# Head sums of the q and k norms: four fp32 quarter products per pair of tiles, against two fp32r products per tile of split squares

## The chip, the core and the metric

One core of a Trainium2 chip runs the whole program. The metric is the device time of one execution in microseconds, the median of several runs. The profile shown is of one execution, taken by the hardware profiler. PE is TensorE's matmul, PEld its weight load, DVE is VectorE, ACT ScalarE, POOL GpSimd, SP the engine that issues most DMAs.

## The reference

Two transformer blocks in a row on one sequence of 512 tokens of width 1024, fp32. What matters here is the norm of the heads in the first block:

```python
def rms_norm(x, g):
    xf = x.astype(jnp.float32)
    r = lax.rsqrt(jnp.mean(xf * xf, axis=-1, keepdims=True) + RMS_EPS)
    return (xf * r).astype(x.dtype) * g
...
dq = rms_norm(dq.reshape(B, T, DIFF_HEADS, 2, DIFF_QK_DIM)..., diff_q_norm_g[layer])
dk = rms_norm(dk.reshape(B, T, DIFF_HEADS, 2, DIFF_QK_DIM)..., diff_k_norm_g[layer])
nq = rms_norm(nq.reshape(B, T, NSA_KV_HEADS, NSA_GROUP, NSA_HEAD_DIM)..., nsa_q_norm_g[layer])
k_slc = rms_norm(nkv[2], nsa_k_norm_g[layer, 1])
k_win = rms_norm(nkv[4], nsa_k_norm_g[layer, 2])
```

Each head has 64 features, and every q and k of a head is divided by the root of the mean of its 64 squares. After that come differential attention (diff), compressed and selected attention (nsa), an output projection, and the second block (index top-k attention, a convolution, gates, a feed-forward layer).

## The kernel before, in words

The kernel is one program for the five engines, written instruction by instruction with semaphores. A planner at its top (lines 175 to 690) walks once through the whole computation and appends steps to one list, `plan`; each engine's block then runs through this list and emits its own part of every step. So the order on each engine is the plan's order, and an engine never passes over a step for which it waits. `tick` advances a counter after each piece of a projection; `later(n, ...)` puts a step n ticks behind.

**Projections.** A weight matrix is loaded in units of 256 columns (`raw`), split by ScalarE into a rounded fp32r part `w_hi` (line 1092) and by GpSimd into the rest `w_lo` (line 1030); activations are split the same way (`h_hi`, `h_lo`). A product then is three fp32r matmuls, hi x hi, lo x hi and hi x lo (line 1864), and a tile of 128 features x 512 tokens is 24 such matmuls over 8 pieces of the contraction, in two groups of 12. Tiles rotate over four PSUM banks. The units of the first block come in the order q of diff (first half), the input of the compression, k of diff (first half), q and k of diff (second halves), q of nsa (two units), k of nsa, then v and gates.

**Head norms.** Seven of these units hold q or k: dq, dk, dq, dk, nq, nq and nsa's k (kind `kd`). Each has two tiles of two heads, and they are called pair 1 to pair 7 below. For a tile, ScalarE squares the PSUM bank into `scratch(t)`, a slot of the tensor `L` (lines 1119 to 1123); of the pair's second tile the two halves of 64 rows change places. VectorE waits for the square and copies the bank out, times the gain (line 1401). One tick after the unit's last group, `sums` (lines 1895 to 1906) waits for the second square and multiplies the four halves by 64x64 blocks of ones / 64 in fp32, into four quarters of two banks:

```python
for n, t in enumerate(pair):
    for half in range(2):
        rows = slice(DH * half, DH * half + DH)
        o = DH * (half ^ n)
        ins = mm(bank[banks[half]][o:o + DH, :], ones[rows, rows], scratch(t)[rows, :], start=True, stop=True)
```

One tick later ScalarE takes the roots, two instructions of 64 rows for each tile (lines 1155 and 1156); two ticks after the sums VectorE takes the reciprocals of both tiles (line 1460) and GpSimd multiplies (line 1040). On VectorE these two reciprocals can stand between the evacuations of a later pair's first and second tile. The tick between a unit's end and its sums is a group of 12 matmuls, except for pairs 2 and 4: there it is the first half of the fp32 product of the compression's hidden layer (line 2028), and the second half follows the sums. VectorE prepares the input of that product with additions over strided windows (line 1436).

**Memory.** `L` is a ring of seven 512-column slots (scratch of the norms, later logits), `PT` three slots for transposed probabilities; at the start PT also holds small vectors and a one-hot table. GpSimd clears part of PT early (line 1052).

Of the kernel before, what the change touches and what calls it, by code (L numbers as in the profile page):

```python
# [111 lines left out]
def build(nc, a, out):  # L112
# [129 lines left out]
    def evacuated(t):  # L242

        if t.kind in NORM:
            ax_slot(t)
            t.x_in = upto("aux_in")
            t.ve = upto("ve_evac")
            left[t.bank] = [("ve_evac", t.ve)]
        elif t.kind in AUX_COPY:
            ax_slot(t)  # L250
            t.x_in = upto("aux_in")
            left[t.bank] = [("aux_in", t.x_in)]
        elif t.kind in ("cmp", "kik", "z", "nz"):
            t.norms, t.auxes = count["norm_done"], count["aux_done"]
            t.sc = upto("sc_evac") if t.kind in ("z", "nz") else None
            t.ve = upto("ve_evac")
            left[t.bank] = [("ve_evac", t.ve)]
        elif t.kind == "hidden":
            t.hid = upto("hid_done", 2)
            left[6] = left[7] = [("hid_done", t.hid)]  # L260
        elif t.kind == "residual":
            t.res = upto("res_done")
            left[t.bank] = [("res_done", t.res)]
            emit("evacuate", t=t)
            emit("row", nth=norms_so_far[0], half=t.idx[0], i=t.idx[1], res=t.res)
            return
        elif t.kind in ("branch_a", "branch_b"):
            t.branch = upto("branch_done")
            left[t.bank] = [("branch_done", t.branch)]
        else:  # L270
            t.sc = upto("sc_evac")
            left[t.bank] = [("sc_evac", t.sc)]
        emit("evacuate", t=t)

    def aux(t):
# [4 lines left out]
        left[t.aux_bank] = [("aux_copied", t.copied)]  # L280
        emit("aux", t=t)

    def sums(pair):

        banks = [take(AUXB[0]) for _ in pair]
        done = upto("aux_done")
        for t in pair:
            t.aux, t.root = done, upto("aux_root")
        for b, _ in banks:
            left[b] = [("aux_root", pair[1].root)]  # L290
        emit("sums", pair=pair, banks=[b for b, _ in banks], waits=[w for _, waits in banks for w in waits])
        later(1, lambda: emit("roots", pair=pair, banks=[b for b, _ in banks]))
# [401 lines left out]
    with ctx:  # L694
# [17 lines left out]
        xres = sb("xres", [P, NT, D])  # L712
        zs = sb("zs", [P, NT, D])
        pool = sb("pool", [P, 16384])
        L = sb("L", [P, LRING, T])
        PT = sb("PT", [P, PRING, T])
        st = sb("st", [P, 304])
        hid = sb("hid", [P, 2, 2, 2 * NCMP])
        kc = sb("kc", [P, 2 * NCMP])
        kc_t = sb("kc_t", [P, 2 * NCMP])  # L720
# [132 lines left out]
        squares, base_done, roots, xn_done = sem("squares"), sem("base_done"), sem("roots"), sem("xn_done")  # L853
        h_hi_done, h_lo_done = sem("h_hi_done"), sem("h_lo_done")

        aux_in, aux_done, aux_root, aux_copied = sem("aux_in"), sem("aux_done"), sem("aux_root"), sem("aux_copied")
        recip_done, norm_done, kd_done = sem("recip_done"), sem("norm_done"), sem("kd_done")

# [162 lines left out]
        def _(pool_e):  # L1021
# [22 lines left out]
            for kind, e in plan:  # L1044
                if kind == "split" and e["u"].lo_by == "lo_done":
                    split_lo(e["u"])
                    if e["u"] is dv_u[-1]:
                        finish(nk_u.tiles[1])
                if kind == "small_arrays":

                    pool_e.wait_ge(rows_done, 2)
                    nc.gpsimd.memset(PT[:, 0:2, 3 * P:T], 0.0).then_inc(zero_done, 1)
                    pool_e.dma_start(bias_dram, bias_row[:, 0:BIASW]).then_inc(scratch_in, 16)
                if kind == "finish" and e["t"] is not nk_u.tiles[1]:
                    finish(e["t"])
                if kind == "attended" and e["which"] == "nsa":
                    last = jobs["nsa"][-1]
                    pool_e.wait_ge(scratch_in, 16)
                    pool_e.wait_ge(s_done, last.r + 2)
                    pool_e.wait_ge(pv_done, last.n + 1)  # L1060
                    pool_e.dma_start(bh, bass.AP(bias_dram.tensor, 0, [[1, P], [BIASW, DSA_HEADS], [1, T]]))\
                          .then_inc(bias_in, 16)
                if kind == "ffn":
                    n0 = e["n"]

                    def ffn_lo(n, value):
                        pool_e.wait_ge(hi_done, value)
                        for o in range(0, ND * 256, PIECE):
                            cols = slice(o, o + PIECE)
                            nc.gpsimd.tensor_tensor(w_lo[:, n % 2, cols], raw[:, n % 2, cols],  # L1070
                                                    w_hi[:, n % 2, cols].bitcast(F32), ALU.subtract).then_inc(lo_done, 1)

                    with pool_e.Fori(0, FFN_STEPS) as f:
                        ffn_lo(n0 + 1, f * 2 + order[n0 + 1].hi_end)
                        ffn_lo(n0, f * 2 + order[n0 + 2].hi_end)
# [3 lines left out]
        def _(sc):  # L1079
# [22 lines left out]
            def evacuate(t):  # L1102
# [12 lines left out]
                if kind in NORM + AUX_COPY:  # L1115
                    if t.x_in == 1:
                        sc.wait_ge(setup_done, 1)
                    wait_free(sc, t.ax_waits)
                    if kind in NORM and idx % 2:
                        act_fn(scratch(t)[0:DH, :], src[DH:P, :], ACT.Square)  # L1120
                        act_fn(scratch(t)[DH:P, :], src[0:DH, :], ACT.Square).then_inc(aux_in, 1)
                    else:
                        act_fn(scratch(t), src, ACT.Square if kind in NORM else ACT.Copy).then_inc(aux_in, 1)
                if kind in ("z", "nz"):
                    if kind == "nz" and idx == 0:
                        sc.wait_ge(norm_done, t.norms)
# [24 lines left out]
            def roots_of(pair, banks):  # L1151

                sc.wait_ge(aux_done, pair[0].aux)
                for n, t in enumerate(pair):
                    act_fn(scratch(t)[0:DH, :], bank[banks[n]][0:DH, :], ACT.Sqrt, bias=eps[0:DH, :])
                    act_fn(scratch(t)[DH:P, :], bank[banks[1 - n]][DH:P, :], ACT.Sqrt, bias=eps[DH:P, :]).then_inc(aux_root, 1)

            def scaled(i):

# [55 lines left out]
            def attend(which, k):  # L1215
# [9 lines left out]
                if 0 <= k - LAG < len(js):  # L1225
                    job = js[k - LAG]
                    w, rows = job.width, NCMP if job.compressed else P
                    if job.compressed:
                        sc.wait_ge(zero_done, 2)
                    for c in range(job.nt):  # L1230
                        t = job.t + c
# [123 lines left out]
        def _(ve):  # L1355
# [39 lines left out]
            def evacuate(t):  # L1395
                kind, idx, src = t.kind, t.idx, bank[t.bank]
                if kind in NORM:
                    ve.wait_ge(aux_in, t.x_in)
                    if kind in ("nq", "kd") and idx == 0:
                        ve.wait_ge(hid_mm, 2)  # L1400
                    v.tensor_scalar(dests[kind][:, idx, :], src[:, :], gains[kind](idx), None, ALU.mult).then_inc(ve_evac, 1)
# [409 lines left out]
        def _(pe):  # L1811
# [82 lines left out]

            def sums(pair, banks, waits):

                pe.wait_ge(aux_in, pair[1].x_in)
                wait_free(pe, waits)
                if pair[0].aux == 1:
                    pe.wait_ge(const_in, 16)  # L1900
                for n, t in enumerate(pair):
                    for half in range(2):
                        rows = slice(DH * half, DH * half + DH)
                        o = DH * (half ^ n)
                        ins = mm(bank[banks[half]][o:o + DH, :], ones[rows, rows], scratch(t)[rows, :], start=True, stop=True)  # L1905
                ins.then_inc(aux_done, 1)

            def score(job):
# [299 lines left out]
```

## Time and profile before

| what | value |
|---|---|
| runs, median (lowest to highest) | 1061.18 us (1060.74 to 1061.58), 3 runs |
| the profiled execution's own time | its span, 1059.3 us; what lies around the span is not in the page |
| PE busy | 1049.8 us, 99% |
| PEld / DVE / ACT / POOL busy | 839.1 / 496.7 / 455.8 / 398.5 us |
| chain that ended last | PE 97%, DVE 1%, DMA 1%, ACT 1% |
| of it the head sums, line 1905 | 1% |

The busy times are sums over the span. The chain is followed back from the last instruction: at each step to what released it, or to the instruction before it on its engine. Line 1905 has 56 matmul records, eight to a pair: four matmuls of 64x512 in fp32 make two records each.

### The profile page before, as it was taken

The page shows a single profiled execution, that of the slowest core. Times are in us where ns is not written, and L with a number is a line of the kernel's source. Part 1 is how long each engine was busy: PE and PEld are TensorE (multiplying, and loading weights), DVE is VectorE, ACT ScalarE, POOL GpSimd, SP SyncE. Part 2 cuts the span into 40 slices and gives each one's busy share as a digit, 9 for nine tenths or more (in the row PEclk, how much of TensorE's full clock was granted, in tenths as well). Part 3 has the DMA queues.
Part 4 walks back from the last instruction along what each step waited for, and adds up shares of the span by engine and source line. Part 5 has one row for each costly group of instructions (what it writes and reads, how often), then busy time and mean ns, then how long its engine had stood idle before and what let it go on. Part 6 is the DMA issues. An engine that isn't in the chain of part 4 may idle for free.

```text
span 1059.3 us, 14497 instructions
## 1 busy us (share of the span) xinstructions
PE 1049.8 (99%) x5573; PEld 839.1 (79%) x5573; DVE 496.7 (47%) x1047; ACT 455.8 (43%) x794; POOL 398.5 (38%) x300
## 2 busy tenths in 40 slices
PE   9999999999999999999999999999999999999997
PEld 7777897767678876888777888888888888888886
DVE  5754688875752316998587344230000000032444
ACT  6455557676653425233465414342221221233533
POOL 3555520001025334446000255434435354465772
PEclk9999999999999999999999999999999999999999
DMA  9631221201032331332221232323232323323221
GB/s 296 189 117 54 71 80 41 76 16 47 25 120 80 72 118 41 102 98 80 80 80 41 80 103 96 90 79 110 82 116 79 115 83 103 115 80 100 82 97 80
DMA packets 84724, 95.72 MB, mean 90 GB/s; under 512 B 8121, under 2 KB 70930, under 8 KB 84666
## 3 DMA queue, kind: packets, MB, share of 16 engines
q1 hardware_dynamic: 83706, 92.46, 27.9%
q0 software_dynamic: 560, 2.12, 0.6%
q8 instruction: 38, 0.62, 0.2%
q10 hardware_dynamic: 400, 0.35, 0.1%
q14 instruction: 20, 0.16, 0.0%
HBM read 92.80 MB, written 2.12 MB: 90 GB/s over the span
## 4 chain that ended last, share of the span: by engine, by line
PE 97%; DVE 1%; DMA 1%; ACT 1%; issue 0%; ACTq 0%; DVEq 0%
PE bank L1864 59%; PE bank L2177 23%; PE bank L1923 4%; PE bank L1954 3%; PE bank L1995 3%; PE bank L1971 1%; PE bank L2152 1%; PE bank L1815 1%; PE bank L2028 1%; PE bank L1905 1%; DMA PT<-in_onehot 1%; PE bank L1984 0%; PE bank L1947 0%; PE bank L2073 0%; DVE L L1506 0%
## 5 line engine op out<-in xcount | busy, mean ns | idle before, releaser
L1030 POOL TENSOR_TENSOR w_lo<-raw,w_hi 128x512 fp32r<-128x512 f32 (+1 forms) x190 | 266.8, 1434 | 435.1 <-ACT w_hi L1092 422.6
L1864 PE MATMUL bank<-h_hi,w_hi 128*128 128x512 f32 (+1 forms) x560 | 224.4, 401 | 0.3 <-ACT h_hi L1299 0.2
L1864 PE MATMUL bank<-h_hi,w_lo 128*128 128x512 f32 (+1 forms) x560 | 218.7, 390 | 0.0
L1864 PE MATMUL bank<-h_lo,w_hi 128*128 128x512 f32 (+1 forms) x560 | 217.8, 390 | 0.0
L1092 ACT ACTIVATE w_hi<-raw 128x512 fp32r<-128x512 f32 (+3 forms) x94 | 111.3, 1214 | 118.1 <-PE bank L1864 114.5
L1070 POOL TENSOR_TENSOR w_lo<-raw,w_hi 128x512 fp32r<-128x512 f32 x88 | 110.7, 1290 | 133.5 <-ACT w_hi L1337 67.1
L1864 PE MATMUL bank<-w_hi,h_hi 128*128 128x512 f32 (+2 forms) x397 | 145.4, 366 | 0.0
L1864 PE MATMUL bank<-w_hi,h_lo 128*128 128x512 f32 (+2 forms) x397 | 144.5, 364 | 0.0
L1864 PE MATMUL bank<-w_lo,h_hi 128*128 128x512 f32 (+2 forms) x397 | 144.5, 364 | 0.0
L2177 PE MATMUL bank<-h_hi,w_hi 128*128 128x512 f32 x352 | 137.1, 389 | 0.0
L2177 PE MATMUL bank<-h_hi,w_lo 128*128 128x512 f32 x352 | 137.1, 389 | 0.0
L2177 PE MATMUL bank<-h_lo,w_hi 128*128 128x512 f32 x352 | 136.8, 389 | 0.0
L1864 PEld LDWEIGHTS bank<-h_hi,w_hi 128*128 128x128 f32 (+1 forms) x560 | 104.7, 187 | 30.8 <-issue 8.7
L1864 PEld LDWEIGHTS bank<-h_hi,w_lo 128*128 128x128 f32 (+1 forms) x560 | 104.7, 187 | 22.9
L1864 PEld LDWEIGHTS bank<-h_lo,w_hi 128*128 128x128 f32 (+1 forms) x560 | 104.9, 187 | 21.0 <-DVE h_lo L1762 0.4
L1800 DVE TENSOR_TENSOR pool<-bank,L 128x512 f32 (+1 forms) x22 | 15.2, 691 | 215.7 <-PE bank L2177 215.7
L1864 PEld LDWEIGHTS bank<-w_hi,h_hi 128*128 128x128 f32 x397 | 74.8, 188 | 14.5 <-issue 2.1
L1864 PEld LDWEIGHTS bank<-w_hi,h_lo 128*128 128x128 f32 x397 | 74.8, 188 | 11.8
L1864 PEld LDWEIGHTS bank<-w_lo,h_hi 128*128 128x128 f32 x397 | 74.8, 188 | 11.7
L2177 PEld LDWEIGHTS bank<-h_hi,w_hi 128*128 128x128 f32 x352 | 66.1, 188 | 13.9 <-ACT h_hi L1299 0.2
L2177 PEld LDWEIGHTS bank<-h_lo,w_hi 128*128 128x128 f32 x352 | 66.1, 188 | 13.8
L2177 PEld LDWEIGHTS bank<-h_hi,w_lo 128*128 128x128 f32 x352 | 66.1, 188 | 13.7
(211 smaller groups left out, 1240.4 us busy)
## 6 DMA issues: line engine op xcount, KB each, us to landing
raw<-in_w_in SPq DMA_DIRECT2D x29, 1024.0 KB, 5.3
raw<-in_w_ffn_gate SPq DMA_DIRECT2D x11, 1024.0 KB, 5.3
raw<-in_w_ffn_up SPq DMA_DIRECT2D x11, 1024.0 KB, 5.3
raw<-in_w_out SPq DMA_DIRECT2D x8, 1024.0 KB, 5.0
raw<-in_w_ffn_down SPq DMA_DIRECT2D x8, 1024.0 KB, 5.0
raw<-in_w_in SPq DMA_DIRECT2D x8, 512.0 KB, 4.5
pool<-in_cmp_w SPq DMA_DIRECT2D x4, 1024.0 KB, 9.1
raw<-in_w_ffn_down SPq DMA_DIRECT2D x4, 768.0 KB, 4.3
```

What stands on the lines that cost most here:

```text
L1030: nc.gpsimd.tensor_tensor(w_lo[:, u.n % 2, cols], raw[:, u.n % 2, cols], w_hi[:, u.n % 2, cols].bitcast(F32), ALU.subtract).then_inc(lo_do ...
L1070: nc.gpsimd.tensor_tensor(w_lo[:, n % 2, cols], raw[:, n % 2, cols], w_hi[:, n % 2, cols].bitcast(F32), ALU.subtract).then_inc(lo_done, 1)
L1092: act_fn(w_hi[:, u.n % 2, cols], raw[:, u.n % 2, cols], ACT.Copy).then_inc(hi_done, 1)
L1800: v.tensor_tensor(x, bank[2 + j][:, :], L[:, j, :], ALU.mult).then_inc(act_done, 1)
L1815: return nc.tensor.transpose(bank[t.bank][:, P * i:P * i + P], zs[:, i, P * t.idx:P * t.idx + P], ident)
L1864: ins = mm(bank[t.bank][0:t.m, 0:u.width if u.token else T], stationary, moving, start=first and n == 0, stop=last and n == len(products) ...
L1905: ins = mm(bank[banks[half]][o:o + DH, :], ones[rows, rows], scratch(t)[rows, :], start=True, stop=True)
L1923: ins = mm(bank[S_BANKS[c]][:, columns(job, p)], q, k, start=True, stop=True)
L1954: ins = nc.tensor.transpose(dst[:, o:o + P], L[:, (job.r + c) % LRING, o:o + P], ident)
L1971: ins = mm(O[:, P * p:P * p + P], turned(job.t)[:, o:o + P], dv[:, j, P * g:P * g + P], start=j == 0, stop=j == i)
L1995: ins = mm(O[DH * half:DH * half + DH, P * i:P * i + P], x, turned(job.t + half)[:, o:o + P], start=dsa and j == 0, stop=j == i and (dsa o ...
L2177: ins = mm(bank[2 * j + m][:, :], w[:, k, P * m:P * m + P], x[:, k, :], start=n == 0, stop=n == len(products) - 1)
```

## The change

The block matrix of ones / 64 is rounded once into `ones_r`, 128x128 with two blocks. Each tile's square is split like a weight: ScalarE copies it, rounded, into a slot of `squares_r`, VectorE subtracts that from the square into the slot beside it, and TensorE multiplies both with `ones_r` into one bank. So a pair has four fp32r matmuls of 128x512, each with its own wait: the high part (semaphore `square_hi`) and the low part (`square_lo`). VectorE's evacuation now stands behind its subtraction and the wait for the copy. The halves of the second tile no longer change places, and a root is one instruction of 128 rows. `squares_r` lies on the last slot of L and on PT, so the clearing of PT moves behind the last pair, and ScalarE's wait for it to the third step of diff's attention. The whole diff:

```diff
@@ -243,6 +243,7 @@
 
         if t.kind in NORM:
             ax_slot(t)
+            t.nth = upto("square_hi")
             t.x_in = upto("aux_in")
             t.ve = upto("ve_evac")
             left[t.bank] = [("ve_evac", t.ve)]
@@ -280,10 +281,13 @@
         left[t.aux_bank] = [("aux_copied", t.copied)]
         emit("aux", t=t)
 
+    sums_at = []
+
     def sums(pair):
 
         banks = [take(AUXB[0]) for _ in pair]
         done = upto("aux_done")
+        sums_at.append(done)
         for t in pair:
             t.aux, t.root = done, upto("aux_root")
         for b, _ in banks:
@@ -712,9 +716,12 @@
         xres = sb("xres", [P, NT, D])
         zs = sb("zs", [P, NT, D])
         pool = sb("pool", [P, 16384])
-        L = sb("L", [P, LRING, T])
-        PT = sb("PT", [P, PRING, T])
+        with nc.sbuf_tensor("L", [P, LRING, T], F32) as L, nc.sbuf_tensor("PT", [P, PRING, T], F32) as PT:
+            pass
+        below_squares = sb("below_squares", [P, LRING - 1, T])
+        squares_r = sb("squares_r", [P, 4, T], F32R)
         st = sb("st", [P, 304])
+        ones_r = sb("ones_r", [P, P], F32R)
         hid = sb("hid", [P, 2, 2, 2 * NCMP])
         kc = sb("kc", [P, 2 * NCMP])
         kc_t = sb("kc_t", [P, 2 * NCMP])
@@ -853,6 +860,7 @@
         squares, base_done, roots, xn_done = sem("squares"), sem("base_done"), sem("roots"), sem("xn_done")
         h_hi_done, h_lo_done = sem("h_hi_done"), sem("h_lo_done")
 
+        square_hi, square_lo, ones_done = sem("square_hi"), sem("square_lo"), sem("ones_done")
         aux_in, aux_done, aux_root, aux_copied = sem("aux_in"), sem("aux_done"), sem("aux_root"), sem("aux_copied")
         recip_done, norm_done, kd_done = sem("recip_done"), sem("norm_done"), sem("kd_done")
 
@@ -1046,10 +1054,10 @@
                     split_lo(e["u"])
                     if e["u"] is dv_u[-1]:
                         finish(nk_u.tiles[1])
+                        nc.gpsimd.memset(PT[:, 0:2, 3 * P:T], 0.0).then_inc(zero_done, 1)
                 if kind == "small_arrays":
 
                     pool_e.wait_ge(rows_done, 2)
-                    nc.gpsimd.memset(PT[:, 0:2, 3 * P:T], 0.0).then_inc(zero_done, 1)
                     pool_e.dma_start(bias_dram, bias_row[:, 0:BIASW]).then_inc(scratch_in, 16)
                 if kind == "finish" and e["t"] is not nk_u.tiles[1]:
                     finish(e["t"])
@@ -1116,11 +1124,16 @@
                     if t.x_in == 1:
                         sc.wait_ge(setup_done, 1)
                     wait_free(sc, t.ax_waits)
-                    if kind in NORM and idx % 2:
-                        act_fn(scratch(t)[0:DH, :], src[DH:P, :], ACT.Square)
-                        act_fn(scratch(t)[DH:P, :], src[0:DH, :], ACT.Square).then_inc(aux_in, 1)
-                    else:
-                        act_fn(scratch(t), src, ACT.Square if kind in NORM else ACT.Copy).then_inc(aux_in, 1)
+                    act_fn(scratch(t), src, ACT.Square if kind in NORM else ACT.Copy).then_inc(aux_in, 1)
+                    if kind in NORM:
+                        if t.nth == 1:
+                            sc.wait_ge(rows_done, 2)
+                            sc.wait_ge(const_in, 16)
+                            act_fn(ones_r[:, :], ones, ACT.Copy).then_inc(ones_done, 1)
+                        elif t.nth % 2:
+                            sc.wait_ge(aux_done, sums_at[t.nth // 2 - 1])
+                        sc.wait_ge(aux_in, t.x_in)
+                        act_fn(squares_r[:, 2 * (idx % 2), :], scratch(t), ACT.Copy).then_inc(square_hi, 1)
                 if kind in ("z", "nz"):
                     if kind == "nz" and idx == 0:
                         sc.wait_ge(norm_done, t.norms)
@@ -1152,8 +1165,7 @@
 
                 sc.wait_ge(aux_done, pair[0].aux)
                 for n, t in enumerate(pair):
-                    act_fn(scratch(t)[0:DH, :], bank[banks[n]][0:DH, :], ACT.Sqrt, bias=eps[0:DH, :])
-                    act_fn(scratch(t)[DH:P, :], bank[banks[1 - n]][DH:P, :], ACT.Sqrt, bias=eps[DH:P, :]).then_inc(aux_root, 1)
+                    act_fn(scratch(t), bank[banks[n]][:, :], ACT.Sqrt, bias=eps).then_inc(aux_root, 1)
 
             def scaled(i):
 
@@ -1225,7 +1237,7 @@
                 if 0 <= k - LAG < len(js):
                     job = js[k - LAG]
                     w, rows = job.width, NCMP if job.compressed else P
-                    if job.compressed:
+                    if which == "diff" and k == LAG:
                         sc.wait_ge(zero_done, 2)
                     for c in range(job.nt):
                         t = job.t + c
@@ -1395,7 +1407,9 @@
             def evacuate(t):
                 kind, idx, src = t.kind, t.idx, bank[t.bank]
                 if kind in NORM:
-                    ve.wait_ge(aux_in, t.x_in)
+                    ve.wait_ge(square_hi, t.nth)
+                    v.tensor_tensor(squares_r[:, 2 * (idx % 2) + 1, :], scratch(t), squares_r[:, 2 * (idx % 2), :].bitcast(F32),
+                                    ALU.subtract).then_inc(square_lo, 1)
                     if kind in ("nq", "kd") and idx == 0:
                         ve.wait_ge(hid_mm, 2)
                     v.tensor_scalar(dests[kind][:, idx, :], src[:, :], gains[kind](idx), None, ALU.mult).then_inc(ve_evac, 1)
@@ -1894,15 +1908,14 @@
 
             def sums(pair, banks, waits):
 
-                pe.wait_ge(aux_in, pair[1].x_in)
                 wait_free(pe, waits)
-                if pair[0].aux == 1:
-                    pe.wait_ge(const_in, 16)
+                if pair[0].nth == 1:
+                    pe.wait_ge(ones_done, 1)
                 for n, t in enumerate(pair):
-                    for half in range(2):
-                        rows = slice(DH * half, DH * half + DH)
-                        o = DH * (half ^ n)
-                        ins = mm(bank[banks[half]][o:o + DH, :], ones[rows, rows], scratch(t)[rows, :], start=True, stop=True)
+                    pe.wait_ge(square_hi, t.nth)
+                    mm(bank[banks[n]][:, :], ones_r[:, :], squares_r[:, 2 * n, :], start=True, stop=False)
+                    pe.wait_ge(square_lo, t.nth)
+                    ins = mm(bank[banks[n]][:, :], ones_r[:, :], squares_r[:, 2 * n + 1, :], start=False, stop=True)
                 ins.then_inc(aux_done, 1)
 
             def score(job):
```

VectorE around pair 4 (dk, second half): before, the evacuations (L1401), the reciprocals of pair 3 (L1460) between them, and the copies of the hidden layer (L1731). `pool` is the tensor that holds q and k, L the scratch.

```order
L1401 TENSOR_SCALAR pool<-bank,col 128x512 [waits aux_in]
L1460 RECIPROCAL L<-L 128x512 [waits aux_root] x2
L1401 TENSOR_SCALAR pool<-bank,col 128x512 [waits aux_in]
L1731 COPY pool<-bank 62x128 [waits hid_mm]
L1731 COPY pool<-bank 62x128
```

And now, the same stretch, where L1411 is the new subtraction, L1415 the evacuation, L1474 the reciprocal and L1745 the copy:

```order
L1411 TENSOR_TENSOR squares_r<-L,squares_r 128x512 [waits square_hi]
L1415 TENSOR_SCALAR pool<-bank,col 128x512
L1474 RECIPROCAL L<-L 128x512 [waits aux_root] x2
L1411 TENSOR_TENSOR squares_r<-L,squares_r 128x512 [waits square_hi]
L1415 TENSOR_SCALAR pool<-bank,col 128x512
L1745 COPY pool<-bank 62x128 [waits hid_mm]
L1745 COPY pool<-bank 62x128
```

A subtraction stands ahead of each evacuation; the second one has both reciprocals of the pair before ahead of it. Pair 6 (nq, second half) reads the same, and in pair 2 both subtractions follow the additions of line 1436.

TensorE around the sums of pair 4: before, the two halves of the hidden product (L2028) with the four quarters (L1905) between them.

```order
L2028 MATMUL bank<-pool,zs 62x128 [waits flat_done,w1_in2,kc_done,hid_done]
L2028 MATMUL bank<-pool,zs 62x128 x15
L1905 MATMUL bank<-L,const 64x512 [waits aux_root,aux_in]
L1905 MATMUL bank<-L,const 64x512 x3
L2028 MATMUL bank<-pool,zs 62x128 [waits w1_in3]
L2028 MATMUL bank<-pool,zs 62x128 x15
```

And now, where L2041 is the hidden product, L1916 the high and L1918 the low part of a tile:

```order
L2041 MATMUL bank<-pool,zs 62x128 [waits flat_done,w1_in2,kc_done,hid_done]
L2041 MATMUL bank<-pool,zs 62x128 x15
L1916 MATMUL bank<-squares_r,ones_r 128x512 [waits square_hi,aux_root]
L1918 MATMUL bank<-squares_r,ones_r 128x512 [waits square_lo]
L1916 MATMUL bank<-squares_r,ones_r 128x512 [waits square_hi]
L1918 MATMUL bank<-squares_r,ones_r 128x512 [waits square_lo]
L2041 MATMUL bank<-pool,zs 62x128 [waits w1_in3]
L2041 MATMUL bank<-pool,zs 62x128 x15
```

The sums stay at their place, with four products for four, and each of the four waits for a semaphore of its own; two of them are VectorE's, which the sums did not wait for before.

## Rows read from the trace of the kernel before

**Rows 1.** Waits of TensorE, whole span: total us, times, longest.

```profile
PE bank L1995 <- DVE pool L1547: 0.4, 1, 0.4
```

**Rows 2.** Timeline of TensorE at pair 1: start us, us, engine, line, operation.

```profile
27.66 0.39 PE L1864 MATMUL bank<-h_lo,w_hi 128*128 128x512 f32 x1
27.89 0.39 PE L1864 MATMUL bank<-h_hi,w_lo 128*128 128x512 f32 x1
28.21 1.09 PE L1905 MATMUL bank<-L,const 64*64 64x512 f32 x8
29.23 0.50 PE L1864 MATMUL bank<-h_hi,w_hi 128*128 128x512 f32 x1
29.56 0.39 PE L1864 MATMUL bank<-h_lo,w_hi 128*128 128x512 f32 x1
```

**Rows 3.** Timeline of TensorE at the sums of pairs 2, 4, 6 and 7.

```profile
50.40 1.09 PE L1905 MATMUL bank<-L,const 64*64 64x512 f32 x8
51.42 1.97 PE L2028 MATMUL bank<-pool,zs 128*62 128x128 f32 x32
...
79.79 1.09 PE L1905 MATMUL bank<-L,const 64*64 64x512 f32 x8
...
109.89 1.09 PE L1905 MATMUL bank<-L,const 64*64 64x512 f32 x8
110.91 0.50 PE L1864 MATMUL bank<-h_hi,w_hi 128*128 128x512 f32 x1
...
124.30 1.09 PE L1905 MATMUL bank<-L,const 64*64 64x512 f32 x8
```

**Rows 4.** Timeline of ScalarE: first squares of pairs 4 and 7; in brackets, idle before.

```profile
72.56 0.60 ACT L1123 ACTIVATE L<-bank 128x512 f32<-128x512 f32 x1 [3.56 <-PE bank L1864]
...
113.97 0.60 ACT L1123 ACTIVATE L<-bank 128x512 f32<-128x512 f32 x1 [3.56 <-PE bank L1864]
```

**Rows 5.** Timeline of VectorE at pairs 2, 3, 4 and 6.

```profile
46.40 3.71 DVE L1436 TENSOR_TENSOR zs<-zs,col 128x496 f32<-128x496 f32 x2
50.14 1.41 DVE L1401 TENSOR_SCALAR pool<-bank,col 128x512 f32<-128x512 f32 x2
...
67.09 0.75 DVE L1401 TENSOR_SCALAR pool<-bank,st 128x512 f32<-128x512 f32 x1 [5.69 <-ACT L L1121]
...
74.45 6.56 DVE L1460 RECIPROCAL L<-L 128x512 f32<-128x512 f32 x2 [0.51 <-ACT L L1156]
...
105.16 6.56 DVE L1460 RECIPROCAL L<-L 128x512 f32<-128x512 f32 x2 [1.94 <-ACT L L1156]
111.64 0.65 DVE L1401 TENSOR_SCALAR pool<-bank,st 128x512 f32<-128x512 f32 x1
```

**Rows 6.** Groups of instructions, line 1717: count, busy us, mean ns, idle before.

```profile
L1717 DVE TENSOR_TENSOR w_lo<-raw,w_hi 128x512 fp32r<-128x512 f32 x40 | 26.2, 684 | 6.3 <-ACT w_hi L1092 6.3
```

**Rows 7.** Timelines of GpSimd and VectorE, single operations where both engines are busy.

```profile
49.27 1.92 POOL L1030 TENSOR_TENSOR w_lo<-raw,w_hi 128x512 fp32r<-128x512 f32 x1
72.81 1.30 POOL L1030 TENSOR_TENSOR w_lo<-raw,w_hi 128x512 fp32r<-128x512 f32 x1
...
135.00 0.69 DVE L1465 TENSOR_TENSOR pool<-zs,L 64x512 f32<-64x512 f32 x1
135.04 1.79 POOL L1040 TENSOR_TENSOR pool<-zs,L 128x512 f32<-128x512 f32 x1 [7.75 <-DVE L L1460]
135.70 1.69 DVE L1465 TENSOR_TENSOR pool<-zs,L 64x512 f32<-64x512 f32 x1
```

**Rows 8.** Timelines of VectorE and TensorE where one waits for the other.

```profile
302.27 0.68 DVE L1547 COPY pool<-bank 128x512 f32<-128x512 f32 x1
...
303.09 0.33 PE L1995 MATMUL bank<-pool 128*64 128x128 f32 x2 [0.44 <-DVE pool L1547]
```

**Rows 9.** Windows at the end: length, busy by engine, PEclk, DMA share, GB/s.

```profile
1053.00:1055.00 2.00, 0.16 (x2) 0.00 (x0) 1.79 (x6) 1.73 (x7) 0.00 (x0) 1.00 0.64 262
1055.00:1056.00 1.00, 0.00 (x0) 0.00 (x0) 0.86 (x3) 0.74 (x3) 0.00 (x0) 0.59 0.87 356
```

## The prediction

> **What bounds the kernel.** Three views, in this order. The waits of TensorE over the whole span: after the first ten microseconds no entry is longer than the 0.4 us of [rows 1], which lies at 303 us; between 20 and 280 us the view has no entry at all. So TensorE streams, and whatever is added to its stream, as work or as a wait, lengthens the run by as much, since no later wait on another engine is there to absorb it. Then TensorE's own timeline at the head sums [rows 2, 3]: seven groups of 1.02 us from their start to the start of what follows, none of which waits, because each needs only ScalarE's square, which is done well before. Last, the timelines of ScalarE, VectorE and GpSimd between the groups [rows 4 to 7]: the change puts VectorE between the square and the products, so the reader is to look at what VectorE is doing at 50, 80 and 110 us. It is in long work each time: two additions of 3.71 us together, or two reciprocals, 6.48 us from their start to the start of what follows (105.16 to 111.64) [rows 5].
>
> **What TensorE's own work gives back.** In [rows 2] the product before the group starts at 27.89 and the second one after it at 29.56: 1.67 us for what takes two steps of 0.23 without a group, so a group costs 1.21 us. Of that about 0.1 is the gap on entry (27.89 to 28.21 is 0.32, not 0.23) and 0.1 the slow first product behind it (29.23 to 29.56). Four fp32r products of 128x512, the shape and type of their neighbours, should take four steps: 0.92 us. That is -0.29 us a pair where fp32r products stand on both sides, in pairs 1, 3, 5, 6 and 7. Pairs 2 and 4 stand between two halves of the fp32 hidden product [rows 3], so the two gaps stay: a first step of 0.33, two of 0.23, and 0.32 to what follows, 1.11 us against 1.02, or +0.1. With no wait anywhere the sum would be 5 x -0.29 + 2 x 0.1 = -1.25 us.
>
> **What the new wait costs.** A group's last product now needs for its second tile ScalarE's square, its rounded copy, and VectorE's subtraction. Prices: the square 0.60 [rows 4]; the copy, the same shape on the same engine, taken like it; the subtraction 0.68, the mean of the same operation on weights [rows 6]; from VectorE's end to TensorE's start 0.14 (302.27 + 0.68 to 303.09) [rows 8]; a semaphore between other engines is taken at 0.04; VectorE's next operation starts 0.08 before the last one's recorded end (6.48 against 6.56 for two reciprocals) [rows 5]. The chain alone is 2 us, and from the second tile's end to its group other products take about as long or longer, so alone it would fit. But VectorE works in order, and the subtraction stands behind whatever the plan put there. In pairs 1, 3 and 5 VectorE idles before the second tile (5.69 us in pair 3) [rows 5]. The other four:
>
> Pair 2. VectorE is busy with the additions until 46.40 + 3.71 = 50.11 [rows 5], and both subtractions, with an evacuation of 0.70 (1.41 for two) between them, come after. The first meets GpSimd in an operation that ends at 49.27 + 1.92 = 51.19 [rows 7]. An operation of VectorE with two SBUF sources that met GpSimd's (VectorE from 135.70 to 137.39, GpSimd until 136.83) ended 0.56 after it [rows 7], so this one ends at 51.75, the evacuation at 52.37, the second subtraction at 52.97; last product at 53.11, next hidden product 0.32 later at 53.43. Before it started at 51.42 [rows 3]: **+2.0**.
>
> Pair 4. The first tile's square ends at 72.56 + 0.60 = 73.16 [rows 4], its copy at 73.80. GpSimd is busy until 72.81 + 1.30 = 74.11 [rows 7], so the subtraction ends at 74.67 and the evacuation at 75.29; the reciprocals, which started at 74.45 [rows 5], start at 75.21. The second subtraction starts 6.48 later at 81.69 and ends at 82.37; last product 82.51, next one 82.83, against 79.79 + 1.02 = 80.81 [rows 3]: **+2.0**.
>
> Pair 6. Here the reciprocals wait for the root. ScalarE gains a copy ahead of the roots and loses one of the first tile's two half roots; I take these as equal, so the reciprocals start at 105.16 as before and the subtraction takes the evacuation's place at 111.64 [rows 5]. It ends at 112.32; last product 112.46, next at 112.69, against 110.91 [rows 3] and 0.1 for the slow first product: **+1.7**.
>
> Pair 7. Its first square starts at 113.97 [rows 4] and its group at 124.30 [rows 3], 10.3 us later where pair 4 has 7.2, as a compressed-score product lies between. Square, copy, subtraction (with up to 0.6 for GpSimd) and evacuation end by 116.9, the reciprocals by 123.4; the second subtraction reaches TensorE at 124.2 and is needed at 124.30 + 0.69 = 125.0. No wait, with 0.8 us to spare.
>
> **What costs nothing, and its cover.** Fourteen subtractions put off the evacuations and GpSimd's splits: a bank returns to its ring four tiles later, over 20 us, and the splits run ahead of TensorE's need; if that cover were gone, TensorE would wait for a split as it now does for the subtraction. The copy of the ones lies in ScalarE's time before the second square of pair 1. One 128-row root for two half roots frees ScalarE, for which no one on TensorE waits. The first copy's wait for the group before is met by TensorE's order. Clearing PT moves behind GpSimd's last product of pair 7; attention's third step needs it, well after.
>
> **Sum.** 4 x -0.29 (pairs 1, 3, 5, 7) + 2.0 + 2.0 + 1.7 = +4.5 us. The profiled execution's span of 1059.3 us becomes 1063.8; the median of the runs, 1061.18, stands 1.9 above that span, for what lies around it. Forecast: **1065.7 us**.
>
> **A rule weighed.** Of two-source operations, the one that started at 135.00, 0.04 before GpSimd's, took 0.69, the usual time [rows 7]. In pairs 4 and 6 the subtraction follows the reciprocals directly, while GpSimd's product with that reciprocal starts only after a semaphore, so I price them undisturbed. The Trainium skill (GPSIMD Engine Reference, 8. Key points) says that GpSimd shares its SBUF interfaces with VectorE and contends with its instructions that have two SBUF inputs. Taken without regard to who comes first, that gives the third rival's time instead of mine.
>
> **Rivals.**
> 1. Not slower: the subtraction is ready in time. Its place is VectorE's queue in pairs 2, 4 and 6, and it decides where the second subtraction ends by 51.0, 80.4 and 110.3, 0.14 before the third product is over. Then -1.25 us remain: 1059.9. For it: TensorE waited for nothing here. Against: [rows 5]; by the sums above it is 2.0 us late three times. Chance 0.08, and 0.02 for a gain beyond 0.2% (2.1 us, about what a measurement of this kernel can tell from no change), which would need cheaper products too.
> 2. Milder contention: the first subtractions of pairs 2 and 4 slip past GpSimd. Pair 2 then loses 1.1 and pair 4 1.8: +3.4, 1064.6. For it the operation at 135.00; against it, GpSimd is already running here. 0.20.
> 3. GpSimd first in pairs 4 and 6: each subtraction ends 0.56 after an operation of 1.30 instead of after 0.68, 1.2 us more: +6.9, 1068.1. 0.12.
> 4. The clock. TensorE is busy for 0.16 of the 2 us from 1053, with a granted clock of 1.00, and 0.59 in the microsecond after [rows 9]: it fell to 1.2 GHz after some 2.0 us of idling, nearly as long as the waits of pairs 4 and 6. If it falls there and twelve products of 0.23 [rows 2] take twice as long each time, that is 2 x 2.8 more: 1071.3. Against it: it was still 1.00 after 1.84 us. 0.06. The Trainium skill (TensorE: Matmul & The Clock Gate, Part 1: The HAM clock gate) states that an idle TensorE is gated to half its clock; the rows agree that it happens, at the kernel's end.
>
> That leaves 0.52 for the forecast. Range 1063.4 to 1068.4: below lie pair 2 without loss (1063.8) and waits a little shorter than worked out, above rival 3. Faster 0.02, same 0.08, slower 0.90.
>
> **What would show it.** Right: TensorE's waits get entries on VectorE's subtraction, about 2 us in each of pairs 2, 4 and 6 and none in the other four; groups without a wait take 0.92 us; by the first score product the whole difference of the span is there. Wrong: no such wait (rival 1); waits above 3 us (rival 3); a granted clock under 1.00 before the end (rival 4); or a shift that is gone again after the second attention, if its waits absorb it.

## The result, and the profile after

The changed kernel takes 1067.64 us (median of 4 runs, 1065.89 to 1069.38), the kernel before 1061.04 on the same chip (1060.74 to 1061.58): ratio 1.0061, 95% interval 1.0049 to 1.0073. It is slower, as forecast, by 6.6 us where 4.5 were worked out. The profiled execution is the longest of the four: 1069.38, span 1067.6, 8.3 above the span before.

The waits of TensorE over the whole span have one new entry, the longest of the list; L1918 is the product with the low part, L1411 VectorE's subtraction:

```profile
PE bank L1918 <- DVE squares_r L1411: 5.2, 4, 1.9
```

TensorE's timeline at pairs 1, 2, 4, 6 and 7, to be held against [rows 2, 3] (L1916 is the high part, L2041 the hidden product, L1878 a projection):

```profile
28.27 0.39 PE L1916 MATMUL bank<-squares_r,ones_r 128*128 128x512 f32 x1
28.50 0.39 PE L1918 MATMUL bank<-squares_r,ones_r 128*128 128x512 f32 x1
28.73 0.39 PE L1916 MATMUL bank<-squares_r,ones_r 128*128 128x512 f32 x1
28.96 0.40 PE L1918 MATMUL bank<-squares_r,ones_r 128*128 128x512 f32 x1
29.20 0.39 PE L1878 MATMUL bank<-h_hi,w_hi 128*128 128x512 f32 x1
...
50.24 0.50 PE L1916 MATMUL bank<-squares_r,ones_r 128*128 128x512 f32 x1
51.72 0.51 PE L1918 MATMUL bank<-squares_r,ones_r 128*128 128x512 f32 x1 [0.99 <-DVE squares_r L1411]
52.06 0.39 PE L1916 MATMUL bank<-squares_r,ones_r 128*128 128x512 f32 x1
53.10 0.65 PE L1918 MATMUL bank<-squares_r,ones_r 128*128 128x512 f32 x1 [0.65 <-DVE squares_r L1411]
...
83.18 0.50 PE L1916 MATMUL bank<-squares_r,ones_r 128*128 128x512 f32 x1
...
86.05 0.50 PE L1918 MATMUL bank<-squares_r,ones_r 128*128 128x512 f32 x1 [1.90 <-DVE squares_r L1411]
86.48 2.82 PE L2041 MATMUL bank<-pool,zs 128*62 128x128 f32 x32
89.23 0.80 PE L1878 MATMUL bank<-h_hi,w_hi 128*128 128x512 f32 x1
...
116.72 0.39 PE L1916 MATMUL bank<-squares_r,ones_r 128*128 128x512 f32 x1
...
119.28 0.51 PE L1918 MATMUL bank<-squares_r,ones_r 128*128 128x512 f32 x1 [1.71 <-DVE squares_r L1411]
119.63 0.39 PE L1878 MATMUL bank<-h_hi,w_hi 128*128 128x512 f32 x1
...
133.48 0.39 PE L1918 MATMUL bank<-squares_r,ones_r 128*128 128x512 f32 x1
133.71 0.28 PE L1878 MATMUL bank<-w_hi,h_hi 128*128 128x256 f32 x1
```

Pair 1 takes 0.93 us to what follows, evenly stepped; pair 7 does not wait; pairs 2, 4 and 6 do. VectorE's and GpSimd's timelines show what the subtractions stand behind:

```profile
46.32 3.70 DVE L1450 TENSOR_TENSOR zs<-zs,col 128x496 f32<-128x496 f32 x2
49.95 1.71 DVE L1411 TENSOR_TENSOR squares_r<-L,squares_r 128x512 fp32r<-128x512 f32 x1
51.70 0.75 DVE L1415 TENSOR_SCALAR pool<-bank,col 128x512 f32<-128x512 f32 x1
52.37 0.68 DVE L1411 TENSOR_TENSOR squares_r<-L,squares_r 128x512 fp32r<-128x512 f32 x1
...
44.80 6.32 POOL L1038 TENSOR_TENSOR w_lo<-raw,w_hi 128x512 fp32r<-128x512 f32 x4
...
78.90 6.55 DVE L1474 RECIPROCAL L<-L 128x512 f32<-128x512 f32 x2
85.37 0.62 DVE L1411 TENSOR_TENSOR squares_r<-L,squares_r 128x512 fp32r<-128x512 f32 x1
...
85.53 1.60 POOL L1048 TENSOR_TENSOR pool<-pool,L 128x512 f32<-128x512 f32 x1 [1.94 <-DVE L L1474]
```

Two additions in pair 2 and two reciprocals in pair 4 (and 6) stand ahead, as the order said. The first subtraction of pair 2 is stretched, those that directly follow reciprocals are not; there GpSimd's product is the one that takes longer. One thing is new, in the windows of TensorE's clock (PEclk; columns as in [rows 9]):

```profile
50.00:53.00 3.00, 1.47 (x9) 0.55 (x5) 2.97 (x5) 0.00 (x0) 1.12 (x1) 1.00 0.19 26
53.00:57.00 4.00, 3.90 (x33) 3.36 (x33) 0.71 (x2) 3.19 (x4) 0.07 (x1) 0.57 0.71 242
57.00:60.00 3.00, 3.00 (x16) 2.20 (x14) 2.80 (x3) 1.16 (x1) 3.00 (x3) 1.00 0.00 0
83.00:87.00 4.00, 2.10 (x20) 1.20 (x18) 3.65 (x3) 0.41 (x1) 2.06 (x2) 1.00 0.00 0
87.00:91.00 4.00, 4.00 (x33) 3.35 (x29) 1.61 (x3) 3.94 (x4) 1.40 (x3) 0.57 0.01 4
116.00:122.00 6.00, 4.29 (x19) 3.21 (x19) 3.88 (x3) 1.27 (x1) 4.09 (x4) 1.00 0.00 1
```

Behind pairs 2 and 4 the clock falls to 1.2 GHz for some microseconds in which TensorE is busy, and is back at 2.4 GHz after; behind pair 6 it stays. The difference of the span, by place in this execution (1.90 and 1.03 are from the run below in which the clock holds, 84.83 to 86.73 to 87.76):

| place | worked out | measured |
|---|---|---|
| pairs 1, 3, 5, 7, each | -0.29 | -0.30 |
| pair 2, group to next product (0.16 of it is already the clock) | +2.0 | 53.69 - 50.24 - 1.02 = +2.4 |
| pair 4 | +2.0 | 86.48 - 83.18 - 1.02 = +2.3 |
| pair 6, less 0.1 for the slow product that followed before | +1.7 | 119.63 - 116.72 - 1.12 = +1.8 |
| clock behind pair 2: hidden half 3.34 for 1.90 | none | +1.4 |
| clock behind pair 4: hidden half 2.75 for 1.90, four products 1.76 for 1.03 | none | +1.6 |
| sum | +4.5 | +8.3 |

At the first score product the shift is whole (156.86 against 148.59, 8.3); nothing later absorbs or adds.

### The profile page after: what moved, and what is told of

Same layout as the page of the kernel before. It is cut to its first block, busy times and chain, and to the rows that moved or that the text cites. A ratio compares the mean times of both kernels' runs of the same rounds, so it can differ in the third digit from the quotient of the medians.

```text
span 1067.6 us, 14455 instructions
## 1 busy us (share of the span) xinstructions
PE 1053.5 (99%) x5545; PEld 846.4 (79%) x5545; DVE 509.6 (48%) x1061; ACT 449.4 (42%) x788; POOL 400.5 (38%) x300
## 4 chain that ended last, share of the span: by engine, by line
PE 92%; DVE 5%; SPq 1%; ACT 1%; issue 1%; DMA 0%; DVEq 0%; ACTq 0%
PE bank L1878 55%; PE bank L2190 22%; PE bank L1936 4%; PE bank L1967 3%; PE bank L2008 3%; DVE L L1474 2%; PE bank L1984 1%; PE bank L2165 1%; SPq L976 1%; PE bank L2041 1%; DVE zs L1450 1%; PE bank L1829 0%; DMA pool<-in_distance 0%; DVE squares_r L1411 0%; PE bank L1997 0%
## 5 line engine op out<-in xcount | busy, mean ns | idle before, releaser
L1878 PE MATMUL bank<-h_hi,w_hi 128*128 128x512 f32 (+1 forms) x560 | 224.3, 401 | 0.3 <-ACT h_hi L1311 0.2
L1878 PE MATMUL bank<-h_hi,w_lo 128*128 128x512 f32 (+1 forms) x560 | 218.9, 391 | 0.0
L1878 PE MATMUL bank<-h_lo,w_hi 128*128 128x512 f32 (+1 forms) x560 | 218.0, 390 | 0.0
L1878 PE MATMUL bank<-w_hi,h_hi 128*128 128x512 f32 (+2 forms) x397 | 145.3, 366 | 0.0
L1878 PE MATMUL bank<-w_lo,h_hi 128*128 128x512 f32 (+2 forms) x397 | 144.5, 364 | 0.0
L1878 PE MATMUL bank<-w_hi,h_lo 128*128 128x512 f32 (+2 forms) x397 | 144.5, 364 | 0.0
L1878 PEld LDWEIGHTS bank<-h_hi,w_hi 128*128 128x128 f32 (+1 forms) x560 | 105.0, 188 | 28.0 <-issue 5.6
L1878 PEld LDWEIGHTS bank<-h_hi,w_lo 128*128 128x128 f32 (+1 forms) x560 | 104.9, 187 | 22.9
L1878 PEld LDWEIGHTS bank<-h_lo,w_hi 128*128 128x128 f32 (+1 forms) x560 | 105.2, 188 | 21.0 <-DVE h_lo L1776 0.4
L1878 PEld LDWEIGHTS bank<-w_hi,h_hi 128*128 128x128 f32 x397 | 74.8, 188 | 13.8 <-issue 1.3
L1878 PEld LDWEIGHTS bank<-w_lo,h_hi 128*128 128x128 f32 x397 | 74.8, 188 | 11.8
L1878 PEld LDWEIGHTS bank<-w_hi,h_lo 128*128 128x128 f32 x397 | 74.8, 188 | 11.7
```

Of the source, the lines that this page charges most:

```text
L1878: ins = mm(bank[t.bank][0:t.m, 0:u.width if u.token else T], stationary, moving, start=first and n == 0, stop=last and n == len(products) ...
```

## The experiments

Waits are TensorE's in the profiled execution. Since the first projection product starts between 12.88 and 13.82 us in these executions, before any of the change, the text names that start where it matters.

**The products without the wait.** The second product reads the rounded square once more in place of the low part, so nobody on TensorE waits for the subtraction; the low part is missing from the sums.

```diff
...
-                    pe.wait_ge(square_lo, t.nth)
-                    ins = mm(... squares_r[:, 2 * n + 1, :] ...)
+                    ins = mm(... squares_r[:, 2 * n, :] ...)
```

> The changed kernel, but TensorE does not wait for the subtraction: its second product reads the rounded square again in place of the low part (so the low part is left out of the sums and the rounded one counted twice). VectorE still subtracts; the roots and the next pair's copy wait for it instead. Theory (the loss is TensorE's waits in pairs 2, 4 and 6 and what they do to the clock): no wait is left, the clock stays at 1.00, and what remains is the cheaper group, 5 x -0.3 + 2 x 0.1 = -1.3 us against the kernel before, about 1059.8. Rival (the fourteen subtractions and copies themselves cost time, through GpSimd's splits or banks that come free later): still 1064 or more.

Measured 1059.87 (1059.55 to 1060.22, 11 runs) against 1061.10, ratio 0.9989 (0.998 to 0.9998). TensorE has no wait on L1411 and the clock stays at 1.00 until the end. So the products are worth 1.2 us, as worked out (1.25), and the fourteen subtractions cost nothing by themselves: all that the change loses is in the wait and in what the clock does behind it.

**The wait without the change.** The kernel before, its sums waiting for VectorE's evacuation of the second tile:

```diff
     def sums(pair, banks, waits):
+        pe.wait_ge(ve_evac, pair[1].ve)
```

> The kernel before with one wait added: the sums also wait for VectorE's evacuation of the pair's second tile. No new product, copy or subtraction. Theory: VectorE's order alone is enough. By the rows of before the evacuations end at 51.55 (pair 2), 81.58 (pair 4) and 112.29 (pair 6), 0.14 more to TensorE, against 50.40, 79.79 and 109.89: +1.3, +1.9 and +2.5 us, and none in the other four, 1066.7, plus 1.5 us for each fall of the clock (0 to 2 of them): 1066.7 to 1069.8. Rival (the loss comes from the new subtractions and products): within 1 us of 1061.

Measured 1066.60 (1066.45 to 1069.91), ratio 1.0065 (1.0051 to 1.0079). The trace puts the waits down to issue, in three places:

```profile
PE bank L1906 <- issue: 5.4, 3, 2.4
```

VectorE's order alone gives the loss, 5.5 us, with no subtraction and no copy in the kernel. Three runs stand at 1066.5 with a mean clock of 0.999, two at 1068.87 and 1069.91 with 0.998 and 0.995.

**The clock.** The changed kernel, with TensorE repeating the high product in pairs 2 (4 and 3 times), 4 and 6 (8 times) while it would wait; each repeat writes the high product, which the product behind it writes again.

```diff
+        fill = {2: (4, 3), 4: (0, 8), 6: (0, 8)}.get(pair[1].nth // 2, (0, 0))[n]
+        for _ in range(fill):
+            mm(... squares_r[:, 2 * n, :], start=True, stop=True)
```

> The changed kernel with every wait kept, but in pairs 2, 4 and 6 TensorE repeats the rounded product while it waits (4 and 3 times in pair 2, 8 times in pairs 4 and 6, each 0.23 us). The sums are the same. Theory (two causes, the waits of about 2 us each and, on top, falls of the clock to 1.2 GHz behind them): the subtractions end when they did, so the waits are filled and not lengthened, the clock stays at 1.00 in all profiles until the end, and the time is the forecast without falls, 1065.7, within 0.7, with runs that agree better than the 3.5 us of the changed kernel's. Rival (the spread and the extra 2 us have another cause, as the subtractions' contention): 1067.6 with the same spread.

Measured 1066.07 (1065.84 to 1066.13), +5.0 on its kernel before, ratio 1.0046 (1.0033 to 1.006). The same windows as above:

```profile
53.00:57.00 4.00, 4.00 (x41) 3.26 (x41) 2.12 (x5) 3.38 (x4) 0.25 (x1) 1.00 0.68 234
87.00:91.00 4.00, 4.00 (x19) 2.97 (x19) 3.96 (x4) 2.81 (x4) 2.91 (x3) 1.00 0.00 0
```

The clock holds, and the runs lie within 0.3 us where those of the change spread over 3.5. The loss without a fall is thus 5.0, and the change's lowest run, 1065.89 at a mean clock of 0.999, agrees; its others have 0.998, 0.998 and 0.995.

**All sums one tick later.**

```diff
-            later(1, lambda: sums(group))
+            later(2, lambda: sums(group))
```

> The changed kernel with the sums one tick later in the plan (2 instead of 1), so that TensorE has 12 more products, or the second half of the hidden product, ahead of each group. Theory (what costs is that the subtraction is not ready, by 2.0 us at most): the waits fall to 0.3 us or less, the clock stays at 1.00, pairs 2 and 4 no longer split the hidden product, and each pair gives 0.3 us back: 7 x -0.3 = -2 us against the kernel before, 1059.1. Rival (the reciprocals move back with the sums, so that the subtraction of the next pair is late by the same 2 us again): 1064 or more.

Measured 1061.56 (1061.33 to 1062.13), ratio 1.0005 (0.9996 to 1.0014): 2.5 above what was expected. The loss is gone, and the gain too. Its waits and, at pair 7, VectorE and TensorE:

```profile
PE bank L1936 <- DVE st L1520: 0.7, 1, 0.7
PE bank L1918 <- DVE squares_r L1411: 0.7, 2, 0.5
PE bank L1878 <- DVE zs L1415: 0.4, 1, 0.4
...
116.19 6.55 DVE L1474 RECIPROCAL L<-L 128x512 f32<-128x512 f32 x2
122.67 0.62 DVE L1411 TENSOR_TENSOR squares_r<-L,squares_r 128x512 fp32r<-128x512 f32 x1
123.21 0.73 DVE L1415 TENSOR_SCALAR zs<-bank,col 128x512 f32<-128x512 f32 x1
...
124.00 0.39 PE L1878 MATMUL bank<-w_hi,h_hi 128*128 128x256 f32 x1 [0.42 <-DVE zs L1415]
```

Pair 7's second tile is evacuated behind pair 6's reciprocals, TensorE now asks for that bank before it has the sums to do, and the first scores (L1936) wait for VectorE.

**The same, but pair 7 as in the change.**

```diff
+            later(1 if group[0].kind == "kd" else 2, lambda: sums(group))
```

> As the run in which all sums come one tick later (1061.56), but the sums of nsa's k (pair 7) stay one tick behind their unit. If that run lost its gain because nsa's roots and reciprocals came a tick later and held up VectorE's chain into the first attention scores (a wait of 0.7 us there), this one is 0.7 faster, about 1060.8, and that wait is gone; the wait of 0.4 us for pair 6's evacuation stays. If pair 7's tick has no part in it, the time is 1061.5 again and the wait at the first scores stays.

Measured 1060.27 (1060.02 to 1060.65, 11 runs) against 1061.12, ratio 0.999 (0.9981 to 0.9999). Both waits are gone, not only that at the scores: pair 7's products start at 123.69 and now stand ahead of the product that wants the bank. The two waits were 1.1 us together, of the 1.3 by which the medians differ.

**Pairs 4 and 6 freed by the reciprocals, pair 2 by its place.**

```diff
-            later(1, lambda: sums(group))
+            later(2 if u is dk_u[0] else 1, lambda: sums(group))
...
+        if u in (dq_u[1], nq_u[0]):
+            later(3, lambda: finish(group[0]))
+            later(4, lambda: finish(group[1]))
+            return
```

> The change, with two moves in the plan: of pairs 3 and 5 the second reciprocal (and its multiplication) comes one tick later, so that only one reciprocal of 3.3 us stands between the two evacuations of pairs 4 and 6; and pair 2's sums come one tick later, behind the second half of the hidden product. All of the computation is done. If the waits of pairs 2, 4 and 6 behind VectorE's order are all of the loss, no wait for the low part over 0.5 us is left, the granted clock stays at 1.00 until the end, and the seven groups keep their 0.3 us each, less up to 0.5 in pair 2: about 1059.5 (1059.1 to 1060.2), 1.1 to 1.9 under the kernel before. If the reciprocals that come later delay somebody else (as the run with all sums one tick later suggests: 1061.6), a new wait shows on PE, on an evacuation or at the first attention scores, and the time is 1060.5 to 1061.5.

Measured 1060.89 (1060.35 to 1061.63), ratio 0.9997 (0.9988 to 1.0006). The mechanism holds, one wait of 0.5 us (pair 2) is left, the clock stays at 1.00, and no one new waits; the size is a miss. The time lies where the other theory put it (1060.5 to 1061.5), but that theory's sign, a new wait, is absent. My sum took -0.3 for all seven groups, though the run without the wait had shown that they give 1.2 together. From the first projection product (13.71) to the end of the span the profiled execution takes 1045.3, the run without the wait 1044.6 (from 13.06): 0.7 apart, pair 2's 0.5 and a last product of pair 4 that comes 0.2 late. The rest of the 1.3 us between these two spans, 0.65, is the later start; whether that belongs to this kernel stays open.

**Only the reciprocals moved.** Without the first line of that diff:

> Only the first of the two moves: pairs 4 and 6 are freed, pair 2's sums stay where the change has them, with their wait of about 2 us in two parts. Pair 2's share by itself then is the difference to the run with both moves: 2.0 us, and 1.5 more in executions in which the clock falls behind it. So 1061.5 if it does not fall, 1063.0 if it does.

Measured 1063.39 (1062.35 to 1064.0, 11 runs), ratio 1.0019 (1.001 to 1.0028), in two groups: five runs from 1062.35 to 1062.69 at a mean clock of 0.999, six from 1063.39 to 1064.0 at 0.997 and 0.998. So pair 2 alone costs 1.7 over the run with both moves, and 1.2 more where the mean clock is lower. Expected were 2.0 and 1.5; the expected times, 1061.5 and 1063.0, were too low because they stood on the 1059.5 of the run with both moves. That the slower group is a fall of the clock is likely but not shown: the one profile is of the fastest run, and in it the clock stays at 1.00.

**GpSimd held back in pair 2.** That kernel, with the last piece of the weight split (the operation of 1.92 us in [rows 7]) waiting for pair 2's second subtraction:

```diff
+                    if u is dq_u[1] and o + PIECE >= size:
+                        pool_e.wait_ge(square_lo, 4)
```

> As the run in which only pair 2 still waits (1062.35 to 1064.0, two waits of 1.2 and 0.6 us), with GpSimd's last piece of the weight split beside pair 2 held back until pair 2's second subtraction is done. If that piece is what stretched the first subtraction to 1.72 us, the subtraction takes about 0.7 now, PE's waits in pair 2 fall from 1.8 to about 0.8 us, and the time by 1.0: 1061.4, in a narrow range, as no wait is left behind which the clock falls. If something else stretches it, the waits stay and the time too: 1062.4 to 1064.0. If the weights' low parts come too late instead, a new wait of PE on the next unit's first group shows.

Measured 1061.42 (1060.83 to 1061.93), ratio 1.0002 (0.9993 to 1.0011). VectorE, GpSimd and TensorE in pair 2 (L1417 the subtraction, L1924 the low product):

```profile
50.14 0.67 DVE L1417 TENSOR_TENSOR squares_r<-L,squares_r 128x512 fp32r<-128x512 f32 x1
...
52.33 1.28 POOL L1044 TENSOR_TENSOR w_lo<-raw,w_hi 128x512 fp32r<-128x512 f32 x1 [2.92 <-DVE squares_r L1417]
...
52.24 0.50 PE L1924 MATMUL bank<-squares_r,ones_r 128*128 128x512 f32 x1 [0.64 <-DVE squares_r L1417]
```

The subtraction takes 0.67 and not 1.72, the split 1.28 and not 1.92, and TensorE's waits fall from 1.8 to 0.6. Contention with GpSimd was 1.0 us of pair 2's wait, and it is shown by taking it away.

More of that wait may be of the same kind. In the kernel before, the line of the additions runs twice, and at 35 us GpSimd idles beside it:

```profile
35.13 1.94 DVE L1436 TENSOR_TENSOR zs<-zs,col 128x496 f32<-128x496 f32 x2
...
40.41 1.29 POOL L1040 TENSOR_TENSOR pool<-pool,L 128x512 f32<-128x512 f32 x1 [5.75 <-DVE L L1460]
```

There the two additions take 1.94 us, ahead of pair 2, beside GpSimd's splits, 3.71 [rows 5]. By these rows, an estimate, the splits lengthen them by 1.8 us, more than the 0.6 us of wait that was left; no run took this part away.

**One version from these.** Sums one tick later except pair 7's, and pair 3's second reciprocal one tick later:

```diff
+            later(1 if group[0].kind == "kd" else 2, lambda: sums(group))
...
+        if u is dq_u[1]:
+            later(3, lambda: finish(group[0]))
+            later(4, lambda: finish(group[1]))
+            return
```

> As the run with all sums but those of pair 7 one tick later (1060.27, with a wait of 0.5 and one of 0.2 us left), and pair 3's second reciprocal one tick later as well, so that only one stands before pair 4's second subtraction. If PE's wait of 0.5 us was that reciprocal's, it goes: 1059.8. If it was something else: 1060.3.

Measured 1059.70 (1059.49 to 1060.0, 11 runs) against 1061.12, ratio 0.9987 (0.9978 to 0.9996), with the whole computation done. The time is the expected one, the reason was not: the wait of 0.5 us is pair 2's and stays; in pair 4 only 0.15 went. From the first projection product the profiled execution takes 1045.1, the version without the split reciprocal 1045.0, so what parts the two medians is mostly their start (12.90 and 13.44). It beats both kernels. Of the 1.4 us that it gains on the kernel before, 0.8 comes after the start (the kernel before takes 1045.9 us from 13.37), the rest is mostly the start; that the split reciprocal has a part in the gain is not shown.

## Why the prediction held, and where it did not

- **The bound.** Right. The whole shift reaches the end.
- **The products.** Right: 0.92 us a group, -0.30 for pairs 1, 3, 5 and 7; with no wait anywhere -1.2 (worked out -1.25).
- **Pairs 2, 4 and 6 wait, pair 7 not.** Right in place and nearly in size. In pair 2 the low part of the second tile starts at 53.10, worked out 53.11; the product that follows comes 0.59 behind it, not 0.32. The 0.32 was too small: with the clock held the step is 0.43 in pairs 2 and 4 (53.06 to 53.49 and 84.40 to 84.83 in the run with repeats); the other 0.16 is the clock. The stretched subtraction ended at 51.66 (worked out 51.75), and holding GpSimd back removed 1.0 us. With the clock held, the kernel loses 5.0 where 4.5 was worked out.
- **Who comes first.** Right in pairs 4 and 6: the subtractions took 0.62 and 0.63, so rival 3 fell, and GpSimd's product took 1.60 instead of the 1.27 of the one before it. The Trainium skill (GPSIMD Engine Reference, 8. Key points) has GpSimd contend with VectorE's instructions that have two SBUF inputs; the trace agrees, with 1.71 us for a subtraction that takes 0.67 without GpSimd. In the overlaps read here the operation that started later is the longer one: that product, 0.16 behind the subtraction, and in pair 2 first the last of the four splits (1.93 for 1.28), which starts at 49.19 while the second addition runs, and then the subtraction, which starts at 49.95 while the split runs.
- **The clock.** This is the step that failed, and a granted clock under 1.00 before the end was one of the prediction's own signs of being wrong. Rival 4 had a chance of 0.06, on the ground that the clock was still at 1.00 after 1.84 us of idling, and the sum had no term for it. It fell in the profiled execution behind pair 2 (waits of 0.99 and 0.65 with two products between) and pair 4 (1.90), not behind pair 6 (1.71). Each fall cost about 1.6 us (behind pair 2, 1.4 in the hidden half and 0.16 before it), not 2.8: at a mean of 0.57 over 4 us the clock gave 0.43 x 4 = 1.7 us less, and that is the most that it can cost. The median of 1067.64 is the 1066.1 without a fall and one of them; that every run's excess is one or two falls is read from times and mean clocks alone, as only one execution of the change has a profile. The third digit of a mean clock decides little by itself: the kernel before has runs with 0.998 and with 0.999. The Trainium skill (TensorE: Matmul & The Clock Gate, Part 1: The HAM clock gate) has an idle TensorE gated to half its clock: the rows agree, in the middle of the kernel too, with 0.57 behind these waits.
- **What costs nothing.** Right: copies, subtractions, roots and the later clearing of PT left no wait of their own.
- **The range.** That 1067.64 lies in it is in part luck. Its upper end was set for rival 3, which fell; the clock, priced at 1071.3 and left out of the range, took that room because a fall cost less and the median has about one. The longest run, 1069.38, lies above the range.

## What to carry to other kernels

A new producer on a stream that never waits is priced by what stands ahead of it in its engine's order, not by its own duration: here 0.7 us of subtraction cost 5 because reciprocals and additions came first, and the kernel before lost 5.5 by the bare wait. What stands ahead may itself be slowed by a third engine, as the subtraction of pair 2 was by GpSimd. Where the stream is TensorE's, add the clock that may fall behind each wait as a term of the sum with a range, not as a distant rival. The cure is in the plan: one tick later for the consumer, but checked pair by pair, since for the last pair the delay itself moved to the path.

## What the runs showed that was not expected

The clock fell behind nearly the same waits in one profiled execution and not in another: behind 0.99 and 0.65 us in pair 2 of the change, not behind 1.18 and 0.64 at the same place in the kernel with only pair 2's wait, of whose eleven runs six are slower and show the lower mean clock. Nor did it always fall behind the longer wait: in the profiled execution of the bare wait it stayed at 1.00 behind three waits, up to 2.4 us. A window at half clock with TensorE 98% busy (53 to 57 us) looks like any other in the busy row; only the clock column tells.
